# Routed experts: 64-row and 32-row expert places in two halves of 1792 channels instead of four quarters of 896

### Which function is being tuned?

```python
D_MODEL, SEQ, N_EXPERTS, TOP_K, D_FF_EXPERT = 1024, 256, 8, 2, 3584

def swiglu(x, w_gate, w_up, w_down):
    return (jax.nn.silu(x @ w_gate) * (x @ w_up)) @ w_down

def moe_swiglu(x, w_router, b_router, w_gate, w_up, w_down):
    B, S, D = x.shape
    xt = x.reshape(B * S, D)
    logits = (xt @ w_router).astype(jnp.float32) + b_router.astype(jnp.float32)
    top_v, top_i = lax.top_k(logits, TOP_K)
    gates = jax.nn.softmax(top_v, axis=-1)
    combine = jnp.einsum('tk,tke->te', gates, jax.nn.one_hot(top_i, N_EXPERTS, dtype=jnp.float32))
    out = jnp.zeros_like(xt)
    for e in range(N_EXPERTS):
        out = out + combine[:, e:e + 1].astype(xt.dtype) * swiglu(xt, w_gate[e], w_up[e], w_down[e])
    return out.reshape(B, S, D)
```

### What does the change do?

Places whose shape is (64,) or (32,) alone become "narrow": two chunks of 1792 channels each instead of four of 896. A gate or up unit of a narrow chunk is one block of 128 input rows with all 1792 channels (7,168-byte rows), still one slot. The two quarters of a chunk take the places side by side in the PE array that gate and up took before; SiLU times up leaves the hidden rows of both quarters below each other, and one transpose per channel block serves both. A narrow chunk takes 16 + 8 = 24 slots. The (128,), (128, 32) and (64, 32) places stay as they were. The turns go wide, wide, narrow, twice, in the first three pairs, and lane 0, lane 1, twice, in the last pair, whose two places are both narrow; the gathers and picks between turns move with them.

```diff
@@ -76,7 +76,10 @@
 MORE = 6
 COLS = NI + MORE
 TMAX = max(CAPS)
-TURNS = [(0, 0, 1, 0, 1, 0, 1, 1)] + [(0, 1) * MC] * (NI // 2 - 1)
+NARROW = 2
+MN = NARROW * MW
+TURNS = [(0, 1) * NARROW if CAPS[i] <= 64 else (0, 0, 1) * NARROW for i in range(0, NI, 2)]
+PICKS_AT = [1 if len(a) == 2 * NARROW else 2 for a in TURNS]
 FIRST_DONE = [len(a) - a[::-1].index(0) for a in TURNS]
 
 
...
@@ -150,10 +153,10 @@
             first, then = [("xg", 2 * p + 1, 0)], [("xg", 2 * p + 1, 1)]
         if pos == 1 and p:
             first, then = [("sc", p - 1, 0)], [("sc", p - 1, 1)]
-        if pos == 2:
-            then = [("pt", p)]
-        if pos == 6 and 2 * p + 2 < NI:
-            first, then = [("xg", 2 * p + 2, 0)], [("xg", 2 * p + 2, 1)]
+        if pos == PICKS_AT[p]:
+            then = then + [("pt", p)]
+        if pos == FIRST_DONE[p] - 1 and 2 * p + 2 < NI:
+            first, then = first + [("xg", 2 * p + 2, 0)], then + [("xg", 2 * p + 2, 1)]
         return first, then
 
     def gather_part(self, it, part):
...
@@ -227,6 +230,12 @@
         t = self.tokens(it)
         return [(0, t)] if t <= P else [(0, P), (P, t - P)]
 
+    def narrow(self, it):
+        return self.shape(it) in ((64,), (32,))
+
+    def chunks(self, it):
+        return MC // NARROW if self.narrow(it) else MC
+
     def k_pieces(self, it):
         n = 512 // self.tokens(it)
         return [(k, min(k + n, KT)) for k in range(0, KT, n)]
...
@@ -234,7 +243,7 @@
     def r_pieces(self, it):
 
         out = []
-        for base, rows in self.row_tiles(it):
+        for base, rows in [(0, NARROW * self.tokens(it))] if self.narrow(it) else self.row_tiles(it):
             n = min(512 // rows, MB)
             out += [(base, rows, r, min(r + n, MB)) for r in range(0, MB, n)]
         return out
...
@@ -266,6 +275,21 @@
 
     def gate_up(self, it, c):
         shape = self.shape(it)
+        if self.narrow(it):
+            for i in range(KT - 1):
+                self.event(("kh", it, c, i))
+            if shape[0] == 64:
+                for kind, s, who, bank in (("g", 0, "A", 0), ("g", 1, "A", 1), ("u", 0, "V", 2),
+                                           ("u", 1, "V", self.misc())):
+                    self.add((kind, it, c, s), who, bank)
+            else:
+                for kind, who in (("g", "A"), ("u", "V")):
+                    self.add((kind, it, c, 0), who, self.rolling())
+            last = ("u", it, c, 1 if shape[0] == 64 else 0)
+            for i in range(KT):
+                for kind in "gu":
+                    self.load(it, c, kind, i, last if i == KT - 1 else ("kh", it, c, i))
+            return
         if shape[0] == P:
             for kind, who in (("g", "A"), ("u", "V")):
                 for h in range(UH - 1):
...
@@ -292,7 +316,18 @@
                 self.quiet(("ws", it, c, s))
 
     def down(self, it, c):
-        keys = self.y_keys(it) if c == MC - 1 else []
+        keys = self.y_keys(it) if c == self.chunks(it) - 1 else []
+        if self.narrow(it):
+            for m in range(NARROW):
+                ends = keys and m == NARROW - 1
+                self.load(it, c, "d", 2 * m, ("dh", it, c, m))
+                self.load(it, c, "d", 2 * m + 1, keys[0] if ends else ("dn", it, c, m))
+                self.event(("dh", it, c, m))
+                if ends:
+                    self.add(keys[0], "A", keys[0][2])
+                else:
+                    self.event(("dn", it, c, m))
+            return
         self.load(it, c, "d", 0, ("dh", it, c))
         early = 32 in self.shape(it) and keys and keys[-1][2] != 7
         self.load(it, c, "d", 1, ("dn", it, c) if early or not keys else keys[-1])
...
@@ -895,10 +930,16 @@
                 elif k is not None:
                     sp.wait_ge(m_ready, later(experts.base[0], experts.per, k))
                 full = unit_full[s] if k is None else more_full[s]
-                a = c * MW
+                narrow = experts.narrow(it)
+                a = c * (MN if narrow else MW)
                 if kind == "d":
+                    a, half = a + h // 2 * MW, h % 2
                     src = moe_w_down[0, e, a:a + MW, :].rearrange("e (p r) n -> p (e r n)", r=MB)
-                    sp.dma_start(unit(it, c, kind, h), src[:, h * DOWN * UNIT:(h + 1) * DOWN * UNIT]).then_inc(full, 16)
+                    sp.dma_start(unit(it, c, kind, h),
+                                 src[:, half * DOWN * UNIT:(half + 1) * DOWN * UNIT]).then_inc(full, 16)
+                elif narrow:
+                    src = (moe_w_gate if kind == "g" else moe_w_up)[0, e, h * P:(h + 1) * P, a:a + MN]
+                    sp.dma_start(unit(it, c, kind, h), src.rearrange("e p n -> p (e n)")).then_inc(full, 16)
                 else:
                     src = (moe_w_gate if kind == "g" else moe_w_up)[0, e, h * UK * P:(h + 1) * UK * P, a:a + MW]
                     sp.dma_start(v3(unit(it, c, kind, h), UK),
...
@@ -1926,9 +1972,20 @@
             def hidden(it, c, k=None):
 
                 shape = experts.shape(it)
+                if shape == (32,):
+                    m_wait_drained(dve, ("g", it, c, 0), k)
+                    m_arrived(dve, ("u", it, c, 0), k)
+                    b = m_bank(("u", it, c, 0))
+                    for m in range(NARROW):
+                        for s in range(2):
+                            q = slice(64 * m + 32 * s, 64 * m + 32 * s + 32)
+                            ins = V.tensor_tensor(hid[32 * m:32 * m + 32, s * MH:(s + 1) * MH], e_silu[q, 2, :],
+                                                  b[q, 0:MH], ALU.mult)
+                    ins.then_inc(m_drained["V"], 1)
+                    return
                 for s in range(2):
                     cols = slice(s * MH, (s + 1) * MH)
-                    if shape[0] == P:
+                    if shape[0] == P or experts.narrow(it):
                         m_wait_drained(dve, ("g", it, c, s), k)
                         m_arrived(dve, ("u", it, c, s), k)
                         V.tensor_tensor(hid[:, cols], e_silu[:, s, :], m_bank(("u", it, c, s))[:, 0:MH],
...
@@ -2367,6 +2424,27 @@
                                 event(ins)
                     return ins
 
+                def halves():
+                    one = 1 if shape[0] == 64 else 0
+                    for i in range(KT):
+                        tokens_in(i)
+                        for kind in "gu":
+                            unit_wait(pe, it, c, kind, i, k)
+                            w = unit(it, c, kind, i)
+                            for s in range(2):
+                                key = (kind, it, c, s * one)
+                                if i == 0 and (one or not s):
+                                    m_open(pe, key, k)
+                                for m in range(NARROW):
+                                    q = 64 * m if one else 64 * m + 32 * s
+                                    ins = M(m_bank(key)[q:q + shape[0], 0:MH], x[:, i, 0:shape[0]],
+                                            w[:, m * MW + s * MH:m * MW + (s + 1) * MH], start=(i == 0),
+                                            stop=(i == KT - 1))
+                                if i == KT - 1 and (one or s):
+                                    event(ins)
+                        if i < KT - 1:
+                            event(ins)
+
                 def quad(h):
                     base = experts.quad_rows(it)
                     key = ("w", it, c)
...
@@ -2418,12 +2500,37 @@
                             ins = M(dst, src[:, r, :], ident[0:rows, 0:rows], start=True, stop=True)
                     event(ins)
 
+            def halves_down(it, c, k):
+
+                n = experts.tokens(it)
+                lane = experts.lane(it)
+                last = c == experts.chunks(it) - 1
+                opens = c == 0 and not (n == 32 and lane and experts.shares(it))
+                wide = 512 if n == 64 else 256
+                for m in range(NARROW):
...
+                    for r in range(MB):
+                        if r in (0, 3):
+                            unit_wait(pe, it, c, "d", 2 * m + r // 3, k)
+                        ends = dict(start=(opens and m == 0 and r == 0), stop=(last and m == NARROW - 1 and r == MB - 1))
+                        for q in range(DM // wide):
+                            a = r * DM + q * wide
+                            big = DOWN * UNIT
+                            w = unit(it, c, "d", 2 * m + a // big)[:, a % big:a % big + wide]
+                            y = ps[5 + lane][64 * q:64 * q + 64, :] if n == 64 else \
+                                ps[7][32 * q:32 * q + 32, 256 * lane:256 * lane + 256]
+                            ins = M(y, hidT[:, r, n * m:n * m + n], w, **ends)
+                        if r in (3, MB - 1):
+                            event(ins)
+
             def down(it, c, k=None):
 
                 shape = experts.shape(it)
```

(32 more changed lines are left out.)

### Where does the old version spend its time?

How to read it: one execution, slowest core, us unless ns; L and a number is a source line. 1 busy time by engine, 2 the same in 40 slices (tenths; PEclk the granted TensorE clock), 3 DMA queues, 4 the chain that set the end, 5 groups by cost and what they waited for, 6 DMA issues and landing times.

```text
span 1422.3 us, 18648 instructions
## 1 busy us (share of the span) xinstructions
PE 1331.0 (94%) x7762; PEld 753.4 (53%) x7762; DVE 466.4 (33%) x1035; ACT 279.3 (20%) x519; POOL 98.4 (7%) x115
## 2 busy tenths in 40 slices
PE   6989999999899979999999999999999999987775
PEld 5846599999684655454554444453433344332322
DVE  7998865554678541130101010110110100100002
ACT  3542444342263100000011010110110101000001
POOL 4530000000451000000000000000000000000000
PEclk9999999999899989999999999999999999999999
DMA  9433344438032288899999868989999999999994
GB/s 308 141 119 118 119 178 178 178 128 315 2 98 79 78 327 309 321 414 411 412 414 410 358 261 360 391 339 411 410 415 411 410 416 411 411 415 412 411 415 197
DMA packets 126734, 423.50 MB, mean 298 GB/s; under 512 B 21632, under 2 KB 23864, under 8 KB 118456
## 3 DMA queue, kind: packets, MB, share of 16 engines
q1 hardware_dynamic: 121464, 421.75, 75.7%
q10 hardware_dynamic: 5184, 0.52, 0.4%
HBM read 421.20 MB, written 1.05 MB: 297 GB/s over the span
## 4 chain that ended last, share of the span: by engine, by line
PE 74%; DMA 14%; DVE 8%; issue 1%; SPq 1%; ACT 1%; POOL 0%; DVEq 0%; ACTq 0%
PE psall L2349 14%; DMA m_ring<-in_moe_w_down_dram 12%; PE psall L2443 11%; PE psall L2364 8%; PE psall L2381 6%; PE psall L2054 4%; PE psall L2454 3%; PE psall L2269 3%; PE psall L2152 3%; PE psall L2271 3%; PE psall L2270 3%; PE psall L2218 2%; PE psall L2320 2%; PE psall L2481 2%; PE psall L2416 2%; PE psall L2251 1%
## 5 line engine op out<-in xcount | busy, mean ns | idle before, releaser
L2364 PE MATMUL psall<-m_ring,xeT 128*64 128x448 f32 x1024 | 202.5, 543 | 22.7 <-DMA m_ring<-in_moe_w_up_dram 21.6
L2443 PE MATMUL psall<-m_ring,hidT 128*64 128x512 f32 (+1 forms) x672 | 201.0, 597 | 17.1 <-DMA m_ring<-in_moe_w_down_dram 16.2
L2349 PE MATMUL psall<-m_ring,xeT 128*128 128x448 f32 x512 | 194.4, 540 | 0.0
L2364 PEld LDWEIGHTS psall<-m_ring,xeT 128*64 128x64 f32 x1024 | 73.5, 137 | 140.0 <-issue 139.0
L2349 PEld LDWEIGHTS psall<-m_ring,xeT 128*128 128x128 f32 x512 | 96.6, 190 | 92.4 <-issue 92.2
L2443 PEld LDWEIGHTS psall<-m_ring,hidT 128*64 128x64 f32 (+1 forms) x672 | 72.6, 154 | 136.2 <-issue 120.1
L1938 DVE TENSOR_TENSOR hid<-e_silu,psall 64x448 f32<-64x448 f32 x32 | 19.9, 623 | 354.6 <-ACT e_silu L1271 352.5
L1619 DVE TENSOR_TENSOR w_lo<-ring,w_hi 128x1024 fp32r<-128x1024 f32 x66 | 80.4, 1224 | 67.8 <-ACT w_hi L1215 67.8
L2381 PE MATMUL psall<-m_ring,xeT 128*32 128x448 f32 x1024 | 102.0, 542 | 0.0
L2269 PE MATMUL psall<-hnT_hi,w_hi 128*128 128x256 f32 x352 | 99.7, 283 | 0.7 <-DVE hnT_lo L1757 0.7
L2271 PE MATMUL psall<-hnT_hi,w_lo 128*128 128x256 f32 x352 | 99.5, 283 | 0.0
(11 more groups left out here) (327 smaller groups left out, 1454.7 us busy)
## 6 DMA issues: line engine op xcount, KB each, us to landing
m_ring<-in_moe_w_gate_dram SPq DMA_DIRECT2D x128, 896.0 KB, 20.1
m_ring<-in_moe_w_up_dram SPq DMA_DIRECT2D x128, 896.0 KB, 17.1
m_ring<-in_moe_w_down_dram SPq DMA_DIRECT2D x64, 1792.0 KB, 19.2
ring<-in_w_in_dram SPq DMA_DIRECT2D x10, 2048.0 KB, 12.8
ring<-in_ffn_w_gate_dram SPq DMA_DIRECT2D x5, 2048.0 KB, 10.4
ring<-in_ffn_w_up_dram SPq DMA_DIRECT2D x5, 2048.0 KB, 7.6
ring<-in_ffn_w_down_dram SPq DMA_DIRECT2D x5, 2048.0 KB, 7.8
ring<-in_w_out_dram SPq DMA_DIRECT2D x4, 2048.0 KB, 8.0
```

The costliest lines, as they stand in the source:

```text
L2349: ins = M(m_bank(key)[:, 0:MH], x[:, i, 0:P], weights(kind, i, s), start=(i == 0), stop=(i == KT - 1))
L2364: ins = M(m_bank(key)[64 * n:64 * n + 64, 0:MH], x[:, i, 0:64], weights(kind, i, s), start=(i == 0), stop=(i == KT - 1))
L2443: ins = M(y, hidT[:, r, 0:shape[0]], rows(r, 512 * n, 512), **ends)
```

### What were the times without the change?

| | before |
|---|---|
| median of 3 runs | 1423.94 us |
| profiled execution | 1424.28 us, span 1422.3 us |
| PE busy | 1331.0 us (94%) |
| DVE, ACT busy | 466.4 us (33%), 279.3 us (20%) |
| mean granted clock of PE | 0.987 |
| DMA, whole span | 423.50 MB, mean 298 GB/s |
| packets | 126734, of them 118456 under 8 KB |
| a 896 KB gate unit, issue to landing | 20.1 us |
| a 1792 KB down unit, issue to landing | 19.2 us |

### What was expected?

From about 600 us PE was taken to bound the kernel up to 960 us, the weight stream afterwards. 1424 us less 5 for PE and 9 for the rate made 1410 us, range 1397 to 1426.

### Faster or slower?

New time over old: 0.9952, so close to no change.

The changed kernel takes 1417.75 us (median of 6 runs, 1417.08 to 1420.83), the kernel before in the same session 1425.41 us (6 runs). The ratio is 0.9952, 95% interval 0.9940 to 0.9965: 0.5% faster, where 14 us had been forecast. The medians differ by 7.7 us; the ratio, which uses all runs, makes it 6.8. Further on, a difference in us between timed kernels is that of the ratio, and medians stand beside it.

What follows compares the result with a forecast made beforehand.

Steps and rivals of the forecast that it cites:

- a stream bounded by PE up to about 960 us, and by itself afterwards, sets the end: From about 600 us on: end is the last stop's end, plus bytes left at stream rate, plus an unchanged tail.
- the gathered order loses nothing: Narrow chunks take 24 slots against a ring of 18; two wide turns ahead fill it, so no loss was claimed.
- fewer transposes in the stretch that PE bounds take 4 to 7 us off the time: Before 960 us, four groups of seven 32-row transposes go, each 1.03 us plus its gap: 4 to 7 us less.
- The fourth group of seven: One of four groups of seven 32-row transposes claimed to go before 960 us, each taking 1.03 us.
- The gap of 0.8 us: On PE, idle time of about 0.8 us claimed before each group of seven 32-row transposes.
- longer rows are the larger term: After 960 us, 7,168-byte rows load 103 MB of gate and up 11 us faster; 8 to 9 us kept.
- 444 GB/s for 14,336-byte rows: Stream rate taken for the longest rows, beside 407 GB/s for 3,584-byte rows, to estimate about 425 for 7,168-byte rows.
- the prediction's own rule of a fixed time beside the bytes: Each row costs a fixed time beside its bytes; the estimate for 7,168-byte rows was about 425 GB/s.
- a deduction that was not needed: PE nearly full from 960 to 1240 us may lose part of the 11 us rate gain, leaving 8 to 9.
- The way to the other side that the prediction named: After two wide turns the full ring stops the stream, then the 24-slot chunk starves PE: 1432 us; slower 0.15 overall.
- The 1432 us: Time forecast for one more pair of stops of 10 us each, with no gain in rate.
- -5 for PE and -9 for the rate: The forecast's sum: 5 us for transposes removed before 960 us, 9 us for longer rows after it.

### Why the kernel became faster, and by half of what was forecast

The main cause of the gain is the rate of the stream with longer rows. With the whole change in place, but gate and up read in 3,584-byte rows again, the kernel took 1429.4 us, 0.26% more than before the change; with 7,168-byte rows it takes 0.48% less. The rows are worth the difference, 0.74% or 10.5 us; from the two intervals, my estimate is 3 us either way. Of it, 8.4 us are the rate once the stream runs without a stop. The rest comes earlier, where the kernel with short rows also ran at a lower granted clock; that part varies from run to run.

The largest part of the shortfall is the order of the turns, which the prediction had put at nothing: the old kernel with the new order alone took 1428.8 us, 0.27% or 3.8 us more than before.

The table has four times of one profiled execution of each kernel, in us. Besides the three kernels just named there are two with one half of the change each: only the 64-row places narrow, with the old turns in the first two pairs, and only the 32-row places narrow, with the new turns there. The layer is entered with VectorE's first product of SiLU and up. The last stop of the weight stream, the last time that it stands still for want of a free slot, ends when the 160-row place is through with its fourth gate and up turn. The last wait is PE's last one for weights.

| | layer entered | from there to the end of the last stop | from there to the last wait | last wait |
|---|---|---|---|---|
| before | 551.6 | 397.6 | 455.1 | 1404.3 |
| whole change | 554.2 | 369.5 | 473.9 | 1397.5 |
| whole change, short rows | 552.8 | 376.4 | 482.3 | 1411.6 |
| only 64-row places | 551.6 | 397.4 | 448.0 | 1396.9 |
| only 32-row places | 553.6 | 373.3 | 481.1 | 1408.0 |
| turns alone | 551.8 | 373.4 | 481.9 | 1407.0 |

- **That a stream bounded by PE up to about 960 us, and by itself afterwards, sets the end** held. Once the last stop was over the stream ran through in every kernel, and the tail behind the last wait stayed 18.0 us in the changed kernel as before.
- **That the gathered order loses nothing, since a stream without stops loses nothing,** is the step that failed. The prediction took the bytes left at the last stop as given. They depend on the order. Before the change the second pair went strictly in turn, so that three of the four gate and up turns of the 32-row place were done when the fourth of the 160-row place ended. With wide, wide, narrow only one of its two halves is done there. So 12 slots more are to be loaded from there, 26.7 us of stream, and the PE work moved behind that point brings the point forward by only 24.2 us. The difference, 2.6 us between the profiled executions and 3.8 by the ratio, is lost: PE work can hide under a bound stream there, but the stream gets nothing back from a point that came early.
- **That fewer transposes in the stretch that PE bounds take 4 to 7 us off the time** had the right mechanism and too large a size. Compared with the turns alone, the changed kernel has 21 fewer transposes of 32 rows before the last stop ends, 3.1 us of PE work, and comes to that point 3.9 us sooner; 0.9 us of it is a shorter wait. The fourth group of seven, which the prediction counted too, falls behind that point, where the stream sets the pace. The gap of 0.8 us that was added for each group does not stand in the rows either: they have 1.5 us idle before twelve groups, and it is still 1.5 us after the change. The saving shows in the times too: with only the 32-row places narrow (new turns and long rows there) the kernel took 1425.6 us, 0.23% or 3.2 us less than with the turns alone, and 0.04% more than before. In the kernel with short rows the saving was outweighed by waits and a lower granted clock in the same stretch.
- **That longer rows are the larger term** held: 8 to 9 us were forecast. Of the two rates behind it, 444 GB/s for 14,336-byte rows was too high: it comes from one window of 4 us that counts each packet whole where it starts, and 427 GB/s is what falls into that window. The packets give 405.7 and 426.0 GB/s for the short and the long rows before the change, and the prediction's own rule of a fixed time beside the bytes makes 419 of these for 7,168 bytes (of 407 and 444 it would make 431, not the 425 that it used). 419.4 was measured in the changed kernel. On the 103 MB of gate and up after 960 us that is 8.3 us by my estimate. From the last stop to the last wait the changed kernel gained 8.0 us over the turns alone and 8.4 us over the whole change with short rows. So the term came out because a rate that was too high met a deduction that was not needed: PE waited only 1.2 us for weights between 960 and 1200 us, and its lack of room cost nothing that can be seen.
- **The way to the other side that the prediction named,** a full ring and then a drained one, was real, and smaller than feared. PE waits 1.8 us for down weights behind the narrow chunk in the first pair (before the change 1.5 us at most, with the turns alone 2.7 us), not 10, and the rate outweighed it. The 1432 us named for it do not follow from two stops of 10 us beside 5 us saved on PE, which make 1439.

So the sum that was forecast as -5 for PE and -9 for the rate was, inside the layer of the profiled executions, +2.6 for the turns, -3.9 for the transposes with the shorter wait, and -8.0 for the rows: -9.4 with the roundings left out. Of that, the profiled execution of the changed kernel had lost 2.5 us before it entered the layer. The timed runs give 6.8 to 7.7 us. The kernel with only the 64-row places narrow confirms the account: old turns in the first two pairs, old stops, and 1416.8 us, 8.1 us less than before. The part for the 32-row places could be left out.

The packets of the changed kernel show the cost of a row: 142 ns for 3,584 bytes, 274 for 7,168 and 539 for 14,336, which is about 132 ns for every 3,584 bytes and some 9 ns for each row beside them. The Trainium skill, page "DMA: Bandwidth & Descriptors", section "Why small descriptors are slow (HBM only)", names a fixed overhead for every packet in the DMA engine. The traces agree in direction, and show a cost even at rows of several KB. The same page's table of specifications puts the HBM limit of one core at about 358 GB/s, which is a stack's 716 GB/s divided by two cores. This program runs on one core, and its stream held 413 GB/s before the change (952 to 1400 us) and 420 after it (932 to 1392 us), so that share did not bind here.

What stays open: whether the timed runs of the changed kernel lose 2 us before the layer, as its profiled one did, or elsewhere. The profiled execution of the kernel with the turns alone lost as much in the first 31 us and made it up before the layer, so a single trace does not settle differences of 2 to 3 us across its whole length. Inside the layer each part has a second figure of another kind: 26.7 us of stream for the order beside 26.8 measured, 3.1 us of transposes and 0.9 us of waiting beside 3.9, and 8.3 us of rate beside 8.0 to 8.4.

### What carries over to other kernels?

When a weight stream alternates between being stopped by a full ring and setting the pace, add up the bytes that are still to come at the last stop, for the old order and the new, before counting PE work that is saved ahead of it: time saved in front is kept only if the bytes behind that point stay the same. Where the stream sets the pace over hundreds of microseconds, a few per cent of its rate are worth more than compute work saved in the same stretch: here 3% on gate and up gave 8 us, and such a change is best made in the places behind the last stop. Compare traces from the entry of the part that was changed, and not from the start of the program.

### What had not been expected of the hardware

Between rows of 3,584 and 7,168 bytes the stream still gained: 413 to 423 GB/s in the last stretch (1240 to 1320 us), with gate and up at 405.5 and 419.4 by the packets. The down rows of 14,336 bytes, which had shown 444 GB/s in one 4 us window, move 426 to 427 GB/s when a packet is counted by its part in the window. A wait of 3.4 us for weights was followed by a stretch of 5 us at a granted clock of 0.50, so that a starved PE lost more than the wait. The granted clock of a stretch is not a property of the program alone: with the same work up to the last stop, the clock from 710 to 715 us was 0.66 in the profiled execution with only the 32-row places narrow and 1.00 in that of the whole change.
